# Casting F2's first down weights straight into their slots, and moving other weight casts, in an eight-core streaming encoder block

### What does this kernel compute?

```python
# D_MODEL 1024, SEQ 4096, D_FF 2816, all float32 in and out
h = h + 0.5 * swiglu(rmsnorm(h, g1), w1, w3, w2)               # F1
z = rmsnorm(h, gm) @ w_in
y_ssm  = s5_mixer(z[..., :512], ...)                           # ends in a gate, w_glu
y_pool = pool_mixer(z[..., 512:], w_pool, pool_scale)
h = h + concat(rmsnorm(y_ssm), rmsnorm(y_pool)) @ w_out
h = h + 0.5 * swiglu(rmsnorm(h, g2), v1, v3, v2)               # F2
h = h + sigmoid(rmsnorm(h, gg) @ w_gate) * rmsnorm(p @ w_proj) # embedding
out = rmsnorm(h)
# swiglu(x, w1, w3, w2) = (silu(x @ w1) * (x @ w3)) @ w2
```

### Which lines change?

- GpSimd no longer converts F2's eight down blocks into the scratch. For window 0 it issues a converting transfer from `wpack` right into the block's slot (`cast_to_slot`), when the slot's block before has been used and, where that one was such a block too, copied. ScalarE's queue then copies the slot to the scratch, issued in the loop over the down tiles. Later windows load these blocks from the scratch as before.
- The other converting transfers are issued at other tile counts, mostly later in the first stage: glu at 45 (38 before), wout0 at 48 (42), wout1 at 50 (45), f2_up0 at 52 (47), up to f2_up10 at 92 (85); proj at 97 (90), gate0 at 100 (142), gate1 at 103 (146).
- The halves of `win_ssm` and the first half of `win_pool` are requested at the end of the first stage's loads, the second half of `win_pool` at `win_ssm`'s place.
- `mix_out` takes yT's tiles 4 to 7 (pooling) before 0 to 3 (state space), with a wait for each tile before its first product.
- In `back`, `pool_out` and `turn` are spread otherwise over the steps of the side work, with VectorE's `turned` and `gate_norm` to match.

```diff
--- before.py
+++ after.py
@@ -191,9 +191,11 @@
 
     direct = [key for key in loads[0:19]] + [("win_ssm", 0), ("win_pool", 0)]
     direct_nr = {key: b for b, key in enumerate(direct)}
+
+    cast_in = [("f2_dn%d" % d, 0) for d in range(8)]
     slot_level, level = {}, [0] * NSLOT
     for n, key in enumerate(loads):
-        if key not in direct_nr:
+        if key not in direct_nr and key not in cast_in:
             level[n % NSLOT] += 16
         slot_level[key] = level[n % NSLOT]
 
@@ -310,6 +312,7 @@
         p_in = sem("p_in")
         w_cast = [sem("w_cast%d" % b) for b in range(len(BLOCKS))]
         w_in = [sem("w_in%d" % s) for s in range(NSLOT)]
+        w_fill = [sem("w_fill%d" % k) for k in range(len(cast_in))]
         stage_in = [sem("stage_in%d" % t) for t in range(3)]
         cast_done = sem("cast_done")
         x_back = [sem("x_back%d" % k) for k in range(8)]
@@ -371,6 +374,8 @@
         def loaded(key):
             if key in direct_nr:
                 return cast_done, 2 * direct_nr[key] + 2
+            if key in cast_in:
+                return w_fill[cast_in.index(key)], 16
             return w_in[load_nr[key] % NSLOT], slot_level[key]
 
         def used_up(key):
@@ -529,10 +534,15 @@
                 blk = ("wout%d" % (m // 4), w)
                 if m % 4 == 0:
                     pe.wait_ge(*loaded(blk))
-                if m == 0:
-                    pe.wait_ge(yn, 8 * w + 8)
-                begin(("O", w, m))
-                product(("O", w, m), lambda k: slot_of(blk)[:, ((m % 4) * 8 + k) * 128:((m % 4) * 8 + k + 1) * 128], yT, 8)
+                key = ("O", w, m)
+                begin(key)
+
+                for k in (4, 5, 6, 7, 0, 1, 2, 3):
+                    if m == 0:
+                        pe.wait_ge(yn, 8 * w + (k - 3 if k >= 4 else k + 5))
+                    o = ((m % 4) * 8 + k) * 128
+                    ins = pe.matmul(bank(key), lhsT=slot_of(blk)[:, o:o + 128], rhs=yT[:, k, :], start=k == 4, stop=k == 3)
+                ins.then_inc(m_full, 1)
 
             def sum_mixed(w):
                 add_up_pairs(("f2", w), sqM, pair_done, pair_nr[("f2", w)])
@@ -776,15 +786,16 @@
                 ssm_out(w, 3)
                 yield
 
-                for gi in range(3):
-                    pool_out(w, gi)
-                yield
-
+                pool_out(w, 0)
+                pool_out(w, 1)
+                yield
+
+                pool_out(w, 2)
                 pool_out(w, 3)
                 turn(w, 0)
+                yield
+
                 turn(w, 1)
-                yield
-
                 turn(w, 2)
                 turn(w, 3)
                 sum_pool_out(w)
@@ -906,6 +917,10 @@
                     act.activation(out=silu_t[:, m % 2, :], in_=up_bank(m, 0), func=AF.Silu, bias=0.0, scale=1.0).then_inc(silu_done, 1)
                 for dt_ in range(8):
                     next(side, None)
+                    blk = ("f%d_dn%d" % (f, dt_), w)
+                    if blk in cast_in:
+                        act.wait_ge(*loaded(blk))
+                        act.dma_start(out=scratch[BPOS[blk[0]], :, 0:SIZE[blk[0]]], in_=slot_of(blk)[:, 0:SIZE[blk[0]]]).then_inc(w_cast[BPOS[blk[0]]], 16)
                     act.wait_ge(d_done, 8 * q + dt_ + 1)
                     square(sqF[:, dt_, :], hT[:, w % 2, dt_, :], d_sq)
                 for _ in side:
@@ -1866,9 +1881,9 @@
                 yield
 
                 turned(w, 0)
+                gate_norm(v, 6, 7)
+                yield
                 turned(w, 1)
-                gate_norm(v, 6, 7)
-                yield
                 turned(w, 2)
                 turned(w, 3)
                 yield
@@ -2040,17 +2055,26 @@
                     pool.wait_ge(f_full, tile)
                     cast(name)
 
+            def cast_to_slot(key):
+                n, name = load_nr[key], key[0]
+                before, half = loads[n - NSLOT], SIZE[name] // 2
+                pool.wait_ge(*used_up(before))
+                if before in cast_in:
+                    pool.wait_ge(w_cast[BPOS[before[0]]], 16)
+                pool.dma_start(out=wslots[:, n % NSLOT, 0:SIZE[name]].rearrange("p (a c) -> p a c", c=half),
+                               in_=wpack[BPOS[name], :, :, 0:half]).then_inc(w_fill[cast_in.index(key)], 16)
+
             pool.wait_ge(const_in, 128)
-            pool.wait_ge(f_full, 36)
+            pool.wait_ge(f_full, 44)
             pool.dma_start(out=wpool[:], in_=wpool_d).then_inc(wpool_in, 16)
-            casts_behind((38, "glu"), (42, "wout0"), (45, "wout1"), (47, "f2_up0"), (49, "f2_up1"), (51, "f2_up2"), (53, "f2_up3"),
-                         (56, "f2_up4"), *[(35 + 5 * j, "f2_up%d" % j) for j in range(5, 11)],
-                         (90, "proj"), (94, "f2_dn0"), (97, "f2_dn1"), (99, "f2_dn2"), (101, "f2_dn3"), (103, "f2_dn4"))
+            casts_behind((45, "glu"), (48, "wout0"), (50, "wout1"), (52, "f2_up0"), *[(52 + 4 * j, "f2_up%d" % j) for j in range(1, 11)],
+                         (97, "proj"), (100, "gate0"), (103, "gate1"))
             for i in range(LAST - 1):
                 load_p(i)
                 x_squares(i + 2)
                 if i == 0:
-                    casts_behind((112, "f2_dn5"), (120, "f2_dn6"), (126, "f2_dn7"), (142, "gate0"), (146, "gate1"))
+                    for key in cast_in:
+                        cast_to_slot(key)
                 add_embedding(i)
             load_p(LAST - 1)
             add_embedding(LAST - 1)
@@ -2063,20 +2087,26 @@
         def sync_program(sp):
             first = set()
 
+            def stage_half(key, h):
+                name, t = key[0], 2 * direct_nr[key] + h
+                half = SIZE[name] // 2
+                if t >= 3:
+                    sp.wait_ge(cast_done, t - 2)
+                sp.dma_start(out=stage[t % 3][:, 0:half], in_=wpack[BPOS[name], :, h, 0:half]).then_inc(stage_in[t % 3], 16)
+
             def load(key):
                 n = load_nr[key]
                 name = key[0]
                 if key in direct_nr:
-                    half = SIZE[name] // 2
-                    for h in range(2):
-                        t = 2 * direct_nr[key] + h
-                        if t >= 3:
-                            sp.wait_ge(cast_done, t - 2)
-                        sp.dma_start(out=stage[t % 3][:, 0:half], in_=wpack[BPOS[name], :, h, 0:half]).then_inc(stage_in[t % 3], 16)
+                    if name[0] == "f":
+                        stage_half(key, 0)
+                        stage_half(key, 1)
+                    return
+                if key in cast_in:
                     return
                 before = loads[n - NSLOT]
                 sp.wait_ge(*used_up(before))
-                if before in direct_nr:
+                if before in direct_nr or before in cast_in:
                     sp.wait_ge(w_cast[BPOS[before[0]]], 16)
                 if name not in first:
                     first.add(name)
@@ -2109,6 +2139,12 @@
                     if (f, w) == (1, 0):
                         if key[0] in ("f1_up1", "f1_up4", "f1_up7", "f1_dn7"):
                             ring(1, ("f1_up1", "f1_up4", "f1_up7", "f1_dn7").index(key[0]), 0, 1, 2, 3)
+                        if key[0] == "f1_dn7":
+                            for h in range(2):
+                                stage_half(("win_ssm", 0), h)
+                            stage_half(("win_pool", 0), 0)
+                    elif key == ("win_ssm", 0):
+                        stage_half(("win_pool", 0), 1)
                     elif xw is not None:
                         if key[0][3:] == "up4":
                             ring(xw, 1, 0, 1, 2, 3)
```

More of the change, by code:

```diff
@@ L1868, in back @@
                 turned(w, 0)
-                turned(w, 1)
                 gate_norm(v, 6, 7)
                 yield
+                turned(w, 1)
                 turned(w, 2)
```

### What does the profiler show before the change?

One profiled execution on the slowest core, in us unless ns is written; L12 is line 12 of the kernel. 1 busy time (PEld: TensorE's weight loads), 2 busy tenths in 40 slices (PEclk: granted clock), 3 DMA queues, 4 the chain that ended last, 5 costly groups with the idle time before them and its releaser, 6 DMA issues.

```text
span 2696.4 us, 37511 instructions; the slowest of 8 cores (2669.3 to 2696.4 us)
## 1 busy us (share of the span) xinstructions
PE 2461.2 (91%) x13064; PEld 1119.1 (42%) x13064; DVE 1203.7 (45%) x2207; ACT 998.5 (37%) x1457; POOL 236.4 (9%) x206
## 2 busy tenths in 40 slices
PE   3676679689999999999999999999999999999997
PEld 1242234234444444444444444444444444444343
DVE  2661163344434644364444544364434644363334
ACT  4531223232532444242532444252523344223443
POOL 0000000010301003000301002000301011000030
PEclk8888889889999999999999999999999999999999
DMA  8989979667365435644365445544465436433452
GB/s 257 306 218 203 202 160 183 156 165 211 128 194 201 141 140 175 203 175 158 134 194 198 149 145 166 206 170 158 144 198 186 152 130 191 172 110 103 146 165 106
DMA packets 103029, 465.23 MB, mean 173 GB/s; under 512 B 11584, under 2 KB 11968, under 8 KB 70848
## 3 DMA queue, kind: packets, MB, share of 16 engines
q1 hardware_dynamic: 73296, 385.10, 43.5%
q0 software_dynamic: 8096, 24.77, 7.0%
q10 hardware_dynamic: 21456, 52.96, 5.9%
HBM read 451.39 MB, written 58.72 MB: 189 GB/s over the span
## 4 chain that ended last, share of the span: by engine, by line
PE 80%; DMA 10%; DVE 4%; ACT 3%; issue 2%; SPq 0%; ACTq 0%; DVEq 0%
PE psum L429 40%; PE psum L442 21%; PE psum L410 12%; DMA sb_e_bf<-wpack 5%; DMA sb_wslots<-wscratch 2%; PE psum L550 2%; DMA sb_hT<-wpack 2%; PE psum L398 2%; ACT sb_wslots L999 1%; PE psum L458 1%; PE psum L460 1%; DVE sb_R L1363 1%; ACT L893 0%; DVE sb_hT L1372 0%; DVE sb_yT L1372 0%
## 5 line engine op out<-in xcount | busy, mean ns | idle before, releaser
L429 PE MATMUL psum<-sb_hnF,sb_wslots 128*128 128x512 bf16 x5632 | 1288.8, 385 | 49.2 <-DVE sb_hid L1363 27.4
L429 PEld LDWEIGHTS psum<-sb_hnF,sb_wslots 128*128 128x128 bf16 x5632 | 550.9, 99 | 724.9 <-issue 94.4
L442 PE MATMUL psum<-sb_hid,sb_wslots 128*128 128x512 bf16 x2816 | 620.7, 382 | 25.0 <-ACT sb_wslots L999 20.3
L1363 DVE TENSOR_TENSOR sb_hid<-sb_silu_t,psum 128x512 bf16<-128x512 f32 x352 | 242.0, 687 | 830.3 <-PE psum L429 665.1
L442 PEld LDWEIGHTS psum<-sb_hid,sb_wslots 128*128 128x128 bf16 x2816 | 276.6, 98 | 363.9 <-issue 37.8
L906 ACT ACTIVATE sb_silu_t<-psum 128x512 f32<-128x512 f32 x352 | 209.8, 596 | 396.4 <-PE psum L429 385.2
L884 ACT ACTIVATE sb_sqF<-sb_hT 128x512 bf16<-128x512 f32 x200 | 122.2, 626 | 544.2 <-DVE sb_hT L1409 539.1
L1409 DVE SCALAR_TENSOR_TENSOR sb_hT<-psum,sb_hT 128x512 f32<-128x512 f32 x128 | 88.5, 691 | 415.7 <-PE psum L442 415.7
L410 PE MATMUL psum<-sb_hnM,sb_wslots 128*128 128x512 bf16 x744 | 170.4, 383 | 21.9 <-ACT sb_wslots L999 21.5
L2025 POOL TENSOR_TENSOR sb_R<-sb_R,sb_rstdE 128x512 f32<-128x512 f32 x56 | 80.9, 1445 | 1128.3 <-DVE sb_R L1599 1128.3
L410 PE MATMUL psum<-sb_yT,sb_wslots 128*128 128x512 bf16 x512 | 115.7, 379 | 9.0 <-DVE sb_yT L1372 8.0
(11 more groups left out here) (135 smaller groups left out, 1740.4 us busy)
## 6 DMA issues: line engine op xcount, KB each, us to landing
sb_wslots<-wscratch SPq DMA_DIRECT2D x211, 1024.0 KB, 5.2
sb_wslots<-wscratch SPq DMA_DIRECT2D x120, 704.0 KB, 5.1
sb_yT<-x SPq DMA_DIRECT2D x112, 256.0 KB, 6.3
sb_hT<-wpack SPq DMA_DIRECT2D x17, 1024.0 KB, 16.0
sb_hT<-x ACTq DMA_DIRECT2D x64, 256.0 KB, 5.0
out<-sb_hT ACTq DMA_DIRECT2D x64, 256.0 KB, 3.8
wscratch<-wpack POOLq DMA_DIRECT2D x15, 1024.0 KB, 22.7
wscratch<-sb_wslots ACTq DMA_DIRECT2D x13, 1024.0 KB, 11.5
```

What stands on the lines that cost most here:

```text
L429: ins = pe.matmul(up_bank(m, second), lhsT=slot_of(blk)[:, o:o + 128], rhs=hnF[:, k, :], start=k == 0, stop=k == 7)
L442: ins = pe.matmul(dn_bank(dt_), lhsT=slot_of(blk)[:, k * 128:(k + 1) * 128], rhs=hid[:, k, :], start=k == 0, stop=k == NM - 1)
L1363: return dve.tensor_tensor(out=o, in0=a, in1=b, op=op)
```

### What were the times without the change?

| what | value |
|---|---|
| time, median of three runs | 2700.87 us |
| profiled execution, its own time | 2697.95 us |
| its span, on the slowest core (0) | 2696.4 us (cores 2669.3 to 2696.4) |
| TensorE matmuls busy | 2461.2 us, 91% |
| VectorE, ScalarE, GpSimd busy | 45%, 37%, 9% |
| output projection's products, 512 of 379 ns | 9.0 us idle before them in the whole run, 8.0 of it on VectorE's writing of yT |
| DMA | 465.23 MB, mean 173 GB/s |

### Faster or slower?

The kernel now needs 1.2% less time.

The changed kernel takes 2667.75 us, median of 4 runs, against 2704.78 us for the kernel before; the ratio is 0.988 (95% interval 0.985 to 0.991), about 33 us in 2700. The profiled execution took 2669.08 us; its span is 2667.5 us, on core 1. Some executions, of any kernel here, show a lower granted clock on the cores of one die and take longer: the medians in microseconds include them, the ratios and the gains worked out from ratios leave them out, and the one trace so disturbed (first casts later, 0.87 against 0.97) is read on its other four cores, 4 to 7.

The account below looks back on a forecast made before the run. The prediction took TensorE, busy 91% of the span, to bound the kernel nearly everywhere. Gains of 19, 9, 5, 11 and 8 us made -52; +15 for the slots left net -37, forecast 2664 us, range 2630 to 2692.

Parts of the forecast that it names:

- The moves of weights: Conversions, requests and slots of weights in the first stages: the prediction's terms other than the re-order, together 29 us won.
- The wait of 21.5 us for the second half of the pooling input goes, worth 19 us: Before about 800 us: pooling input weights, requested too late, should be there if requested with win_ssm; about -19 us.
- Fewer casts beside the first down products, and none of F2's down weights in the second stage, worth 9, 5 and 11 us: Four first-stage casts move behind the down products, -9; eight F2 casts leave the second stage: f2_up0 load -5, proj -11.
- Casts into slots must wait for a used and copied slot, +15 us: Down products of F2, block 0: with four slots the fifth block lands near 662 us but is wanted at 647; +15.
- The re-order is worth 8 us: Finer waits before the output projection and the pooling order take most of the 8 us waited on yT, and more; -8.
- It ends slower if the DMA engines are saturated and each of the eight blocks is some 10 us late: Strongest slower case: casts, copies and loads saturate the DMA engines, moved casts only shift waits; 2735 us, slower chance 0.05.

Follow-up runs that it names:

- first casts later: The changed kernel with wout0, wout1 and f2_up0 cast behind 54, 57 and 60 finished tiles, f2_up1 to f2_up10 every 3 tiles from 63; ratio 0.9886.

### Why the time came out as forecast, and the terms did not

The forecast was 2664 us and the kernel took 2667.75. That the total was right is luck, because two errors cancelled. The moves of weights were counted at 29 us and won about 10 when timed alone (2690.07 us, ratio 0.9964); the re-order of the output projection and of the side work was counted at 8 us and won about 22 (2678.68 us, ratio 0.9918).

**The main cause of the measured gain is two changes that have nothing to do with the casts: the small re-order and the early request of the float32 halves of `win_ssm` and `win_pool`, the mixer's input weights.** With the re-order alone the kernel took 2678.68 us, ratio 0.9918; with the early requests alone 2682.33 us, ratio 0.9939, about 16 us. The two without the rest were not run together; the product of their ratios, 0.9858, would give 2662 us, an estimate. The casts into slots and the shifted casts seem to give some of that back: all weight moves together have the ratio 0.9964, less gain than the early requests by themselves. Dated by the stages, the early requests bring F1 of window 2 forward by 20.9 us and all weight moves together by 8.4, so the rest of them costs 12.5 us; the timed ratios say 7 us, and their intervals overlap, so the size of that loss is uncertain, and by the times alone the loss itself.

- *The wait of 21.5 us for the second half of the pooling input goes, worth 19 us.* Right: 16 us as timed with the early requests alone, 20.9 us by the stages. It pays because the DMA engines had stood partly idle, 85% busy between 300 and 400 us on the slowest core, and became full: while TensorE waited, GpSimd, which counts finished tiles, issued no cast for 36.6 us.

- *Fewer casts beside the first down products, and none of F2's down weights in the second stage, worth 9, 5 and 11 us.* This is the step that failed: it counted what leaves a stretch of the run and not what enters it. Of the four 1 MB casts issued during the first down products three move behind them (f2_up0 to f2_up2), not four; wout1 stays, and glu and wout0, which were issued before them, join it. From the second stage five casts of F2's down weights go, not eight (the other three were issued later already), 3520 KB; f2_up0 to f2_up2 and the two gate blocks enter it, 5120 KB. From 180 to 500 us GpSimd's transfers moved 17.75 MB before and 17.17 MB after. The waits named did shrink, the one of 16.9 us for converted down weights and the one of 10.7 us at proj to nothing, though that for f2_up0, counted for 5 us, only from 13.5 to 12.7; but nearly the whole gain came back as other waits.

  The first down products end 28 us earlier on the median core (238.8 against 266.8 us), and the next stage starts 3.8 us later, with a wait of 26.5 us for its first weights on the slowest core. With wout0, wout1 and f2_up0 cast only behind the first stage's last tile, that next stage starts 31 us earlier than in the changed kernel, TensorE then waits up to 28.4 us for f2_up0, and at the start of F1 of window 2 nothing is left of it (646.5 against 645.5 us, medians of four cores). Beside the early requests the shifted casts bring the down products of F2, window 0, forward by 2 us (593.5 against 595.6), not 25. Between 180 and 500 us the DMA engines of the changed kernel are nearly full (88, 100 and 89% busy on the slowest core from 180, 300 and 400 us), and there a wait removed by letting other transfers go first was paid by those. In the times to landing, F1's down halves fell from 22.5 to 8.2 us, with the early requests alone 23.0; the 1 MB casts rose from 22.7 to 35.7, but to 31.9 with the early requests alone, so most of that rise is not the price of the halves. The Trainium skill says (DMA: Bandwidth & Descriptors, section Queues, rings and completion order) that each DMA engine takes turns between the queues that have work for it; the trace agrees as far as the down halves, on SyncE's queue, landed in 8.2 instead of 22.5 us once the casts, on GpSimd's, were issued later; the turns themselves no run shows.

- *Casts into slots must wait for a used and copied slot, +15 us.* Right, and a little small: the down products of F2, window 0, take 55.7 us on the median core with the weight moves alone (48.6 to 58.5) and 38.1 before, +17.6. On the changed kernel's slowest core TensorE waits from the fourth block on, where a wait from the fifth was forecast: 13.2 us in four waits, of 1.4 to 5.1 us. Behind the two longest, of 5.1 and 4.4 us, a block's 22 products took 6.8 and 7.2 us instead of 4.9: the granted clock was 0.72 and 0.67 on the mean there, between its levels of 1.2 and 2.4 GHz, and 1.00 in the other pieces. Casting the eight blocks into the scratch during the up products was no cure as tried: the down products took 38.1 us again, the up products 23 us more, and the kernel 2679.93 us (ratio 0.9929).

- *The re-order is worth 8 us.* The mechanism was right and the term too small: about 22 us were measured. One row of waits was counted, the 8.0 us for yT. The other half, the pooling output's wait for VectorE, has its own row: 1.9 us up to 800 us and 7.6 behind, 1.3 us in each stage. Both go, but for 1.3 us in the whole run. Each stage with pooling and output projection is 3.0 us shorter for 2.6 us of waits: between the same two points of F1, window 2, the median core takes 161.9 us before and 158.9 after. There are six of them. With the output projection's order alone the kernel took 2689.44 us (ratio 0.9969) and was 9.2 us shorter behind 656 us, of 17.5 for the whole re-order; the other half was not run alone.

- *It ends slower if the DMA engines are saturated and each of the eight blocks is some 10 us late.* They were 78 to 92% busy from 590 to 660 us, by core, but the eight blocks were late by some 18 us in all, and not by 10 each. The prediction shows no sum that leads to its 2735 us for this case.

### What carries over to other kernels?

Where the DMA engines are full, a wait removed by reordering their transfers is not a gain yet: list what enters each stretch as well as what leaves it, look for the transfers that will now be late, and count a gain only where the engines had stood idle. Waits of 1.3 us that come back in every stage of a long steady part can be worth as much as one of 21.5 us in the start-up part: here about 22 us by the ratios and 17.5 by the stages, against 16 and 20.9. Add up all their rows, over the whole span. When parts of a change act in different stages, date the stages on every core: here that told 17 us in the steady part from 8 us in a part where the cores differ by 27.

### What did the runs show of the hardware that was not expected?

From 180 to 500 us in the kernel before, converting transfers issued by GpSimd (q0) took as large a share of the 16 DMA engines as plain loads (q1) that moved nearly twice the bytes, counted as in the table (packets, MB, share):

```profile
q0 software_dynamic: 5158, 17.75, 42.7%
q1 hardware_dynamic: 5635, 31.70, 40.0%
```

The MB of q0 are about the sum of what its transfers write (13 of 1024 KB, 5 of 704, and two smaller), and each cast reads twice that. How much of the share is the reading, and how much the converting, no run here tells apart.
